# A table of release order in place of turns for the slots of a weight ring (attention and expert layer, eight cores)

### What is the reference?

```python
mod = silu(c) @ ada_w + ada_b                     # (1, 6*1024)
sh1, sc1, g1, sh2, sc2, g2 = split(mod, 6)
h = rms_norm(x, mix_pre_gain) * (1 + sc1) + sh1
p = h @ w_in                                      # gb, gc, hx, q, k, v: 512 columns each
y = concat(gb * causal_conv(gc * hx, conv_w), moba_attention(q, k, v))
y = group_rms_norm(y, group_gain) @ w_out
x = x + g1 * rms_norm(y, mix_post_gain)
h = rms_norm(x, ffn_pre_gain) * (1 + sc2) + sh2
q = h @ w_pq                                      # 8 heads, two halves of 128
# per head: the 16 best of 128 x 128 product keys -> expert rows, weights g by softmax
a = einsum("td,thkd->thk", h, u[eidx])            # 128 rows of u for each token
y = einsum("thk,thkd->td", g * gelu(a), v[eidx])  # and 128 rows of v
x = x + g2 * rms_norm(y, ffn_post_gain)
```

### What was edited?

`RELEASED` lists the pieces by the order in which they are given back: the "ada" pieces 4 to 7 ahead of 2 and 3 (`k`, `v`), the pieces 10, 11, 16 to 19 ahead of 8 and 9, and 24 to 26 ahead of 22 and 23; from 27 on it is the order of the stream. Piece n waits for piece `RELEASED[n - 12]` and takes its slot. All who read a piece look up its slot and turn in the tables. The order of the pieces, of the issues and of each engine's work, the ring's 12 slots and the bytes stay. The first 12 gathered blocks still wait for the pieces 36 to 47 in order, and take these pieces' slots.

```diff
+RELEASED = [0, 1, 4, 5, 6, 7, 2, 3, 10, 11, 16, 17, 18, 19, 8, 9, 12, 13, 14, 15, 20, 21, 24, 25, 26, 22, 23] + list(
+    range(27, len(STREAM)))
+SLOT_OF, TURN_OF = list(range(RING)), [1] * RING
+for n in range(RING, len(STREAM)):
+    SLOT_OF.append(SLOT_OF[RELEASED[n - RING]])
+    TURN_OF.append(TURN_OF[RELEASED[n - RING]] + 1)
+LAST_USE = RELEASED[len(STREAM) - RING:]
...
         def landed(eng, kind, j):
             n = SLOT_AT[(kind, j)]
-            eng.wait_ge(s_slot[n % RING], 16 * (n // RING + 1))
-            return ring[:, n % RING, :]
+            eng.wait_ge(s_slot[SLOT_OF[n]], 16 * TURN_OF[n])
+            return ring[:, SLOT_OF[n], :]
...
         def block(n):
-            return ring[:, n % RING, :]
+            return ring[:, SLOT_OF[LAST_USE[n % RING]], :]
...
             for n, (kind, j) in enumerate(STREAM):
                 if n >= RING:
-                    if STREAM[n - RING][0] == "ada":
-                        sp.wait_ge(s_ada, int(ADA_SEEN[n - RING]))
+                    last = RELEASED[n - RING]
+                    if STREAM[last][0] == "ada":
+                        sp.wait_ge(s_ada, int(ADA_SEEN[last]))
                     else:
-                        sp.wait_ge(s_wused, int(W_SEEN[n - RING]))
-                sp.dma_start(ring[:, n % RING, :], stream[n]).then_inc(s_slot[n % RING], 16)
+                        sp.wait_ge(s_wused, int(W_SEEN[last]))
+                sp.dma_start(ring[:, SLOT_OF[n], :], stream[n]).then_inc(s_slot[SLOT_OF[n]], 16)
...
-                    last = len(STREAM) - RING + n
+                    last = LAST_USE[n]
...
-                key_lo = low_part(ring[:, SLOT_AT[("k", half)] % RING, :])
-                value_lo = low_part(ring[:, SLOT_AT[("v", half)] % RING, :])
+                key_lo = low_part(ring[:, SLOT_OF[SLOT_AT[("k", half)]], :])
+                value_lo = low_part(ring[:, SLOT_OF[SLOT_AT[("v", half)]], :])
```

### What did one profiled run look like?

The page is one execution under the profiler, slowest core; times in us unless marked ns, Lnnn a source line. Parts: engine busy times, 40 slices in busy tenths (PEclk is TensorE's granted clock), DMA queues, the critical chain, the costliest instruction groups (busy, mean ns, idle before and its releaser), DMA issues.

```text
span 378.9 us, 2734 instructions; the slowest of 8 cores (375.1 to 378.9 us)
## 1 busy us (share of the span) xinstructions
PE 221.4 (58%) x904; PEld 85.0 (22%) x904; DVE 223.4 (59%) x491; ACT 66.3 (18%) x128; POOL 81.1 (21%) x93
## 2 busy tenths in 40 slices
PE   2949599999997059830218542653266326542554
PEld 2414144433382044310102110111011101110111
DVE  0879758833782831753999875466574443444462
ACT  3690361343021120010010021000120000000002
POOL 3027400000000000451006412331232233316000
PEclk9978699999999659985558876666865686766679
DMA  7999989999999999999999999999999999999981
GB/s 194 355 346 330 344 259 304 318 330 348 336 337 341 328 339 346 307 334 326 330 337 326 336 335 323 342 330 333 341 327 332 341 326 334 331 346 331 318 291 51
DMA packets 17873, 121.08 MB, mean 320 GB/s; under 512 B 2114, under 2 KB 2370, under 8 KB 3908
## 3 DMA queue, kind: packets, MB, share of 16 engines
q0 software_dynamic: 9792, 67.11, 52.8%
q1 hardware_dynamic: 7776, 53.61, 42.7%
q10 hardware_dynamic: 292, 0.19, 0.2%
HBM read 120.64 MB, written 0.26 MB: 319 GB/s over the span
## 4 chain that ended last, share of the span: by engine, by line
DMA 53%; PE 16%; DVE 8%; issue 4%; POOL 2%; ACT 2%; SPq 0%; POOLq 0%; DVEq 0%
DMA ring<-uv,row_idx 28%; DMA ring<-stream 19%; DMA ring<-uv,half_idx 7%; PE psum L1088 6%; PE psum L851 3%; DVE ring L781 3%; PE psum L861 2%; DVE ring L567 2%; POOL ring L377 1%; PE psum L917 1%; PE psum L923 1%; PE psum L963 1%; POOL ring L388 1%; DVE conv_u L793 1%; ACT probs L449 0%
## 5 line engine op out<-in xcount | busy, mean ns | idle before, releaser
L1088 PE MATMUL psum<-ring,conv_u 128*64 128x512 f32 x256 | 89.3, 860 | 100.3 <-DVE conv_u L793 100.2
L781 DVE CUSTOM_DVE_ANT_0 ring<-ring,psum 128x1024 f32<-128x1024 f32 x64 | 77.2, 1220 | 66.8 <-DMA ring<-uv,row_idx 64.1
L377 POOL DMA_INDIRECT ring<-uv,row_idx x60 | 56.5, 942 | 233.1 <-DVE row_idx L760 113.8
L567 DVE CUSTOM_DVE_ANT_0 ring<-ring,silu_c 128x1024 f32<-128x1024 f32 x44 | 54.1, 1270 | 24.3 <-DMA ring<-stream 24.3
L1088 PEld LDWEIGHTS psum<-ring,conv_u 128*64 128x64 f32 x256 | 24.0, 198 | 165.1 <-DVE conv_u L793 114.5
L547 ACT ACTIVATE gelu<-dots 128x4 f32<-128x4 f32 x16 | 3.3, 207 | 161.5 <-DVE dots L781 161.5
L917 PE MATMUL psum<-hT,probs 128*128 128x512 f16 x64 | 18.5, 442 | 9.6 <-ACT probs L449 5.1
L358 POOL TENSOR_TENSOR hT<-hT,rstd 128x512 f32<-128x512 f32 x8 | 13.8, 1754 | 23.7 <-PE psum L897 15.6
L1038 PE MATMUL psum<-ring,own 128*64 128x256 f32 (+1 forms) x96 | 16.5, 491 | 1.5 <-DMA ring<-stream 0.8
L871 PE MATMUL psum<-ident,mod 128*64 128x128 f32 x64 | 6.1, 351 | 18.1 <-DVE mod L582 17.0
L923 PE MATMUL psum<-rows,hT 128*128 128x512 f16 x64 | 15.2, 380 | 0.0
(11 more groups left out here) (153 smaller groups left out, 256.4 us busy)
## 6 DMA issues: line engine op xcount, KB each, us to landing
ring<-stream SPq DMA_DIRECT2D x48, 1024.0 KB, 27.1
hT<-xT SPq DMA_DIRECT2D x4, 512.0 KB, 8.1
keys_sb<-keys SPq DMA_DIRECT2D x1, 1024.0 KB, 21.9
ring<-uv,row_idx POOLq DMA_INDIRECT x60, 25.4
ring<-uv,half_idx POOLq DMA_INDIRECT x8, 24.6
out<-tmp SPq DMA_DIRECT2D x1, 128.0 KB, 1.8
out<-tmp ACTq DMA_DIRECT2D x1, 128.0 KB, 1.8
par_sb<-par ACTq DMA_DIRECT2D x1, 48.5 KB, 6.4
```

The source lines that it names most:

```text
L377: pool.indirect_dma_start(out=block(n), out_offset=None, in_=uv, in_offset=bass.IndirectOffsetOnAxis(ap=row_idx[:, g, k:k + 1], axis=0)).t ...
L567: dve.tensor_tensor_reduce(out=w[:, D * j:D * j + D], in0=w[:, D * j:D * j + D], in1=silu, scale=1.0, scalar=0.0, op0=ALU.mult, op1=ALU.ad ...
L781: dve.tensor_tensor_reduce(out=w, in0=w, in1=bank(TWIN_BANK, 2), scale=1.0, scalar=0.0, op0=ALU.mult, op1=ALU.add, accum_out=dots[:, n // ...
L1088: ins = pe.matmul(bank(V_BANK)[OWN * a:OWN * a + OWN, :], w_diag[:, n // BATCH % 2, n % BATCH, :], w[:, BANK * a:BANK * a + BANK], start=( ...
```

### What were the times without the change?

| what | value |
|---|---|
| time, median of 3 | 379.76 us (378.72 to 382.53) |
| profiled execution: its own time, its span | 380.72 us, 378.9 us |
| spans of the eight cores | 375.1 to 378.9 us |
| busy, share of the span | PE 58%, DVE 59%, ACT 18%, POOL 21% |
| DMA moved | 121.08 MB, mean 320 GB/s |
| of it: stream and other loads of SyncE; gathers of GpSimd | 53.61 MB; 67.11 MB |
| chain of waits, largest shares | DMA 53%, PE 16%, DVE 8% |
| one stream piece, issue to landing, median | 27.1 us |
| one gathered block, issue to landing, median | 25.4 us |

### What was predicted before the run?

The kernel was taken as bound by its DMA, all 121 MB having to pass; filling the hole at 50 to 70 us, 3.2 us missing and 2.8 us counted, gave 377.0 us, range 375.4 to 379.2.

### Faster or slower?

The kernel now needs 0.68% less time.

The changed kernel takes 378.08 us (median of 35 runs, 376.67 to 381.95), the kernel before, timed beside it, 381.15 us (35 runs). The ratio is 0.9932, 95% interval 0.9914 to 0.9949: 0.7% faster, some 2.6 us.

The account below looks back on a forecast made before the run.

Parts of the forecast that it names:

- The hole comes from two waits of SyncE for slots that `k` holds: Issue queue, 50 to 70 us: SyncE stands twice, 42.5 us in all, while slots of "ada" pieces behind are free.
- the later pieces find slots: Pieces after 14 to 17 should find slots too, a little tighter about 70 us; no size of its own.
- The tight place about 70 us: Pieces 22 to 25 wait about 70 us for GT1 slots that VectorE works off late.
- The sum: Four stretches at 50 to 70 us lack 1080 kB, 3.2 us at 333 GB/s; 2.8 us counted.
- the doubt whether the stretches with a DMA share near 1 come back: Beyond 1.6 us of plain idleness in the 229 GB/s stretch, the rest may not all come back.
- Nothing behind the hole swallows the gain: After the hole, stream, expert choice, gathers and last block all move forward by the gain, 2.8 us.
- Slower, by new holes about 70 us (381.5 us): New order holds the queue elsewhere, above all at GT1 slots about 70 us, starving a later stage: some 381.5 us.

Follow-up runs that it names:

- the whole table: The changed kernel itself, unchanged, as a control on one further chip: 378.22 us against 380.56 us of the kernel before, ratio 0.9933.

### Why was the prediction right?

The main cause: the rate of the DMA sets the end, and the changed kernel fills a hole in it. At 50 to 70 us the eight cores moved a mean of 302 GB/s before and 340 after. Over 20 us this is 0.76 MB for a core, 2.2 us at 340 GB/s; measured were 0.68%, 2.6 us (1.9 to 3.3 by the interval). With the new slots kept and only the old times of issue put back, the hole and the old time were back too.

- *The hole comes from two waits of SyncE for slots that `k` holds (42.5 us before), and the gain from nothing else in the change.* Shown. With the new slots, but SyncE waiting for the old conditions as well, the hole was back and the ratio to the kernel before was 1.0019 (0.9989 to 1.0048), on a chip on which the whole table was not timed.
- *Both waits matter; the later pieces find slots.* The first part I had not spelled out. With only pieces 2 and 3 (the first `k` and `v`) moved behind the "ada" pieces 4 to 7, the ratio was 0.9979: 50 to 70 us were filled, and 75 to 80 us fell to 247 GB/s over the cores, since the queue was empty just when the second slot of `k` came free. With only 8 and 9 (the second `k` and `v`) moved it was 0.9982, and the first hole stayed (272 GB/s at 50 to 55 us). Each alone leaves one hole; the two together gave 0.9955 and the whole table 0.9933, both on another chip, with medians 0.02 us apart. That the two give more than the sum of each fits these numbers, but the single moves (0.9955 to 1.0003 and 0.9955 to 1.0008) and the whole (0.9906 to 0.9961) ran on different chips and their intervals touch, so the traces carry this point, not the times. The tight place about 70 us that I feared did no harm: 343 GB/s at 70 to 75 us, 320 at 75 to 80 (335 and 324 before).
- *The sum: 3.2 us missing, 2.8 us counted.* The right size, in part by luck: two errors of opposite sign. I took the 3.2 us from core 7, the slowest core and the one with the deepest hole (229 GB/s); the mean of the cores misses 2.2 us. Against that, the doubt whether the stretches with a DMA share near 1 come back was needless: 284, 291 and 321 GB/s over the cores became 339, 336 and 342. They were the wake of the hole. So 1.0 us too much was partly offset by 0.4 us too little; the interval of the measured gain holds the 2.2 as well as the 2.8 us.
- *Nothing behind the hole swallows the gain.* A hole made on purpose, 15.8 us of missing transfer, made the kernel 15.0 us slower than the kernel before, which itself misses about 2 us: 15.8 less 2.2 us would be 13.6. By the median core it was 12.1 us, and it is one run, so the loss carries through in the main; whether in full stays open. On the first chip the rate behind is unchanged (334 and 335 GB/s at 200 to 250 us). It does not hold for every chip as I put it: on one whose TensorE had a mean granted clock of 0.83 at 50 to 100 us, where the first profile of the changed kernel shows 1.00, the first gather of core 5 was issued at 163.75 us instead of 152.23, after the stream had ended, and the changed kernel had a second hole, 222 GB/s at 160 to 170 us. The ratio was 0.9933 there too, and whether the kernel before has this second hole was not seen.
- *Slower, by new holes about 70 us (381.5 us)*: did not come. The predicted 377.0 us lies 1.1 us under the measured 378.08 us, mostly by its start: three runs before had a median of 379.76 us, the 35 timed beside the changed kernel 381.15 us. The same 2.8 us off those give 378.35 us.

### What carries over to other kernels?

Where DMA sets the end, a wait of the issuing queue costs nothing until what it has already issued runs out: compare the bytes issued with the bytes landed at the moment of release, and do so again for the next wait after the first is filled, since the first hole may be all that covers the second. A ring whose slots go in turn is held by its slowest reader; giving slots by order of release needs no further memory. Size a hole from all cores, not from the slowest one, and check it with a hole made on purpose.

### What did the runs show of the hardware?

A pair of cores shares its bandwidth. Before, at 50 to 55 us, core 7 is in its hole (229 GB/s), and core 6, whose queue did not run dry, gets 378, more than any core has in a stretch of 5 us of the undisturbed stream from 15 us on (369 at most in both profiles). From 53 to 56 us, us by us, core 7 moves 107, 74 and 98 GB/s and core 6 401, 410 and 442. Core 6:

```profile
50.00:55.00 5.00, 4.70 (x22) 1.99 (x21) 1.60 (x3) 4.94 (x8) 0.00 (x0) 1.00 1.00 378
```

The Trainium skill says the same ("HBM Reference", Specifications (TRN2)): the two cores of a domain share its bandwidth, about 358 GB/s each when both stream, and about 425 for one alone. The trace agrees in kind: 401 to 442 GB/s here against a mean of 334 with both streaming (200 to 250 us). So part of what one core leaves in its hole can go to its neighbour, and a hole then costs less than its depth on one core tells. It does not show in every hole: with only 8 and 9 moved, core 4 moved 175 GB/s at 50 to 55 us and core 5 no more than 329. The sharing is plain at 10 to 15 us of the profile after, where all stream: in each pair one core has 373 to 392 GB/s and the other 269 to 283, in sum 642 to 673, about twice the 334.

With a hole of some 15 us made on purpose (piece 14 held back), a start from an empty queue can be seen. Core 0 starts again ahead of core 1; the first fence is core 0, the second core 1:

```profile
66.00:67.00 1.00, 1.00 (x6) 0.45 (x5) 0.40 (x1) 0.97 (x2) 0.00 (x0) 1.00 0.47 66
67.00:68.00 1.00, 1.00 (x6) 0.49 (x5) 0.69 (x1) 0.86 (x3) 0.00 (x0) 1.00 0.64 213
68.00:69.00 1.00, 1.00 (x7) 0.41 (x6) 0.00 (x0) 0.00 (x0) 0.00 (x0) 1.00 0.96 401
70.00:71.00 1.00, 1.00 (x7) 0.47 (x5) 0.00 (x0) 0.00 (x0) 0.00 (x0) 1.00 1.04 434
```

```profile
67.00:68.00 1.00, 1.00 (x5) 0.48 (x6) 0.65 (x1) 0.97 (x3) 0.00 (x0) 1.00 0.00 0
68.00:69.00 1.00, 1.00 (x7) 0.46 (x5) 0.53 (x1) 1.00 (x3) 0.00 (x0) 1.00 0.00 0
69.00:70.00 1.00, 1.00 (x6) 0.42 (x5) 0.16 (x1) 0.11 (x1) 0.00 (x0) 1.00 0.62 131
70.00:71.00 1.00, 1.00 (x6) 0.49 (x5) 0.00 (x0) 0.00 (x0) 0.00 (x0) 1.00 1.00 401
```

These rows do not show the sharing: core 0 has 401 GB/s while core 1 moves nothing, but 434 also in the us in which core 1 moves 401. They show that a core can run above its usual 330 to 350 GB/s just after a start, whatever its neighbour does.

They also show what a restart costs. Core 0 issues its first piece at 65.77 us and moves bytes from about 66.5 us (share 0.47 of the us to 67), about 0.8 us later; core 1 issues at 67.01 us, when core 0 is streaming, and moves nothing until about 69.4 us, 2.4 us later. Read the same way, it is 0.8 to 1.0 us on the core that starts first in each of the four pairs and 2.2 to 2.5 us on the second. The first gathers behind the second hole, with the whole table on the other chip, show the same order, about 1.3 to 2.1 us and 2.8 to 3.2, and there the even core is the second in three of four pairs, so it is not a matter of the core's number. And after the fast us that follow a restart the rate fell below 300 GB/s for some 5 us in these two runs, although several pieces stood in the queue: 284 GB/s over the cores at 60 to 65 us with the old waits put back, 292 at 75 to 80 us after the long hole. What makes this second dip was not tried.
